# Order inside the input projection: taps of channels 4 to 7 ahead of the first pooling sums on VectorE, four pooling evacuations ahead of four SiLUs on ScalarE

## The chip, the cores and the metric

The kernel runs on all 8 cores of one Trainium2 chip. Each core works through its own two prompt sequences and four sample streams, and the cores exchange nothing. The time is that of the slowest core in device microseconds; less is better.

## The reference

One layer of a streaming encoder, then a final norm. The part that matters here is the input projection and what becomes of its columns:

```
h = rms_norm(x, norm_mix_w) * (1 + sc1) + sh1
u, z, xbc, dt_raw = split(h @ w_in)
# pooling mixer, windows 2, 4, 8, 16, 256 channels each
pooled = (cs[t] - cs[t - w]) / w - u          -> linear map, scale
# SSD mixer
xbc = silu(conv4(xbc) + conv_b);  x, B, C = split(xbc)
y   = ssd_scan(x, softplus(dt_raw + dt_bias), A, B, C) + d_skip * x
y   = group_rms(y * silu(z)) * ssd_norm_w
x   = x + g1 * (concat(pool, y) @ w_out)
x   = x + g2 * (square(relu(norm(x) @ w_ff1 + b1)) @ w_ff2 + b2)
```

A core has 2 sequences of 4096 tokens of 1024 features; the SSD scan goes over 16 heads with a state of 128.

## The kernel before, in words

A core works through 17 tiles: 16 of 512 prompt tokens (8 per sequence) and one of 64 sample tokens. The work is software pipelined: for tile i the kernel runs the output projection, then `proj` of tile i+1, then the MLP of tile i (`ff1`, `ff2`) in 64 slots, among which the SSD scan of tile i+1 is strewn in four pieces of 128 tokens. Each engine has its own program, written by hand; there is no scheduler. What an engine does next is the order in which its program is written, and semaphores (`w.wait_ge`) hold an instruction until its inputs are there. An instruction that waits holds everything behind it on its engine.

In `proj` (TensorE) 28 groups of 8 matmuls follow each other: x0 to x3, u0 to u3, x4 to x7, u4 to u7, then the 32 transposes of the previous tile's second norm (`norm2`), then x8 to x11, z0 to z3, z4 to z7. Here x is the input of the convolution (12 blocks of 128 channels), u that of the pooling mixer (8 blocks), z the gate. The "channels" of the title are such blocks. A group writes one of four PSUM banks, and `proj_free` makes it wait until ScalarE has emptied the group that used that bank four groups before. So x9 waits for the evacuation of u5, z2 for that of x10, and z5 for that of z1.

ScalarE (helper line L740 for every ACTIVATE) empties the banks: `u_evac` (into U, `sb_G`), `x_evac` (a copy into X, `sb_G`, and the scaled start of the convolution into `tst`, 4 buffers used in turn), `z_evac` (SiLU into `sb_zs`). `x_silu(m)` turns the finished convolution in `tst` into XC and waits for VectorE's taps of that block (dv_tap). `x_evac(m)` may write `tst` only when `x_silu(m - 4)` has read it. `square2` and `rstd` make the statistics of the second norm of the tile before.

VectorE: `taps(t, m0)` makes the three other taps of the convolution of two blocks, 6 SCALAR_TENSOR_TENSOR (L1048) from two SBUF operands each. `pool_windows(t, g)` makes the sums of one window, g + 1 additions (L1040) and one SCALAR_TENSOR_TENSOR into `catT`. `scale2` scales the rows of the second norm (4 TENSOR_SCALAR, L1044), and `norm_evac` empties the transposes of that norm (L1045). The scan later begins on VectorE with `ssd_in` (two TENSOR_TENSOR from PSUM into `sb_nbuf`), among the squares of the MLP (L1040, `sb_G`) and the final norm of an older tile (`final`, L1048, `sb_xres`).

GpSimd (L1434): `add_b2` adds a bias row to each of 4 row blocks as soon as `scale2` has read it; `save` copies the ends of U and X for the next tile (L1458 after u7, L1461 after x11); `seg(n, 0)`, the first work of the scan, waits for the last pooling sum of VectorE (dv_pl), and then come squares of the MLP.

```
            if r > 0:
                kind, m0 = P_RUNS[r - 1]
                w.wait_ge(*{"x": ac_acc, "u": ac_u, "z": ac_z}[kind].at(i, m0 + j))
```

Of the kernel before, what the change touches and what calls it, by code (L numbers as in the profile page):

```python
# [101 lines left out]
def build_program():  # L102
# [123 lines left out]
    def bank(k):  # L226
        return PS[k // 2][:, (k % 2) * 512:(k % 2) * 512 + 512]
# [71 lines left out]
    for i in range(-1, NT):  # L299
        t = tiles[max(i, 0)]  # L300
# [428 lines left out]
    def scalar_program(e):  # L729
        w = Eng(e)  # L730

        def act(out, in_, func, bias=None, scale=None, accum=None):
            kw = {}
            if bias is not None:
                kw["bias"] = bias
            if scale is not None:
                kw["scale"] = scale
            if accum is not None:
                kw["accum_out"] = accum
            return e.activation(out=out, in_=in_, func=func, **kw)  # L740
# [64 lines left out]
        def square2(t, b):  # L805
            i = t.i
            if i + 1 < NT:
                w.wait_ge(*pe_n1.at(i + 1, 3))
            else:
                w.wait_ge(*pe_yt.at(i, 3))  # L810
            w.wait_ge(*po_x2.at(i, b))
            w.wait_ge(*po_x2.at(i, t.nb + b))
            ins = act(nbuf[0:t.bs, b, :], xres[0:t.bs, xslot(i, b), :], AF.Square, accum=ss[0:t.bs, 4 + b:5 + b])
            if b == t.nb - 1:
                ins.then_inc(ac_sq2.sem, 1)
# [28 lines left out]
        def x_evac(t, m):  # L844
            i, T, S, L = t.i, t.T, t.S, t.L
            X = X_p if t.p else X_s
            if m == 0:
                w.wait_ge(*dv_sc1.at(i, t.nb - 1))
                if i > 0:
                    w.wait_ge(*po_x2.at(i - 1, 7))  # L850
            w.wait_ge(*pe_xbc.at(i, m))
            src = bank(m % 4)[:, 0:T].rearrange("p (s l) -> p s l", s=S)
            act(X[:, m, :, 3:3 + L], src, AF.Identity)
            if t.last:
                if m == 0 and t.i == 15:
                    w.wait_ge(d_np, 32)
                if m == 0 and not t.p:
                    w.wait_ge(*po_uh.at(i))
                    w.wait_ge(*po_xh.at(i))
                act(xlast[:, m, 0:S, :], src[:, :, L - 3:L], AF.Identity)  # L860
            if m >= 4:
                w.wait_ge(*ac_conv.at(i, m - 4))
            act(tst[:, m % 4, 0:T], bank(m % 4)[:, 0:T], AF.Identity, bias=vecs[:, V_CB + m:V_CB + m + 1],
                scale=vecs[:, V_CW + 36 + m:V_CW + 36 + m + 1]).then_inc(ac_acc.sem, 1)

        def x_silu(t, m):
            i, T = t.i, t.T
            w.wait_ge(*dv_tap.at(i, 3 * (m - m % 2) + 4 + m % 2))
            act(XC[:, m, 0:T], tst[:, m % 4, 0:T], AF.Silu).then_inc(ac_conv.sem, 1)

        def u_evac(t, m):
            i, T, S, L = t.i, t.T, t.S, t.L
            U = U_p if t.p else U_s
            w.wait_ge(*pe_u.at(i, m))
            src = bank(m % 4)[:, 0:T].rearrange("p (s l) -> p s l", s=S)
            ins = act(U[:, m, :, 15:15 + L], src, AF.Identity)
            if t.last:
                ins = act(ulast[:, m, 0:S, :], src[:, :, L - 15:L], AF.Identity)
            ins.then_inc(ac_u.sem, 1)

        def z_evac(t, z):
            i, Q = t.i, t.Q
            b, n = z % 4, z // 4
            w.wait_ge(*pe_z.at(i, z))
            act(zs[0:Q, b, n * 512:(n + 1) * 512], bank(b)[0:Q, :], AF.Silu).then_inc(ac_z.sem, 1)

        def proj(t):
            i, Q = t.i, t.Q
            pr = tiles[i - 1] if i > 0 else None
            for m in range(4):  # L890
                x_evac(t, m)
                if m == 0:
                    w.wait_ge(*dv_dtr.at(i))
                    act(dte[0:Q, :, :], dtr[0:Q, :, :], AF.Exp).then_inc(ac_dte.sem, 1)
                if m == 1:
                    w.wait_ge(*ac_dte.at(i))
                    act(dtt[0:Q, :, :], dte[0:Q, :, :], AF.Ln, bias=epsb[0:Q, 1:2]).then_inc(ac_dtt.sem, 1)
            for m in range(4):
                u_evac(t, m)
                if m == 0:  # L900
                    w.wait_ge(*pe_cum.at(i))
                    act(eall[0:Q, 0:128], bank(5)[0:Q, 0:128], AF.Exp)
                    act(eall[:, 128:192], bank(5)[:, 128:192], AF.Exp).then_inc(ac_eall.sem, 1)
                if pr is not None:
                    square2(pr, m)
            if pr is not None:
                rstd(pr, 4, ac_sq2, ac_ln2, ac_rs2)
            for m in range(4):
                x_silu(t, m)
                x_evac(t, 4 + m)  # L910
            for m in range(4, 8):
                u_evac(t, m)
                x_silu(t, m)
            for m in range(8, 12):
                x_evac(t, m)
                if pr is not None and m in (8, 9):
                    w.wait_ge(dv_wm.sem, 4)
                    norm_evac(pr, h2, wm2, 1, 2 * (m - 8), pe_n2, ac_h2)
            for m in range(4):
                z_evac(t, m)  # L920
                x_silu(t, 8 + m)
            for m in range(4, 8):
                z_evac(t, m)
# [112 lines left out]
    def vector_program(e):  # L1036
        w = Eng(e)

        def tt(out, in0, in1, op):
            return e.tensor_tensor(out=out, in0=in0, in1=in1, op=op)  # L1040
# [114 lines left out]
        def taps(t, m0):  # L1155
            i, T, S, L = t.i, t.T, t.S, t.L
            X = X_p if t.p else X_s
            w.wait_ge(*po_xh.at(i))
            w.wait_ge(*ac_acc.at(i, m0 + 1))
            for k in range(3):  # L1160
                for m in (m0, m0 + 1):
                    if k > 0:
                        w.wait_ge(dv_tap.sem, 36 * i + 3 * m0 + 2 * k - 1 + m - m0)
                    acc = tst[:, m % 4, 0:T].rearrange("p (s l) -> p s l", s=S)
                    stt(acc, X[:, m, :, k:k + L], vecs[:, V_CW + k * 12 + m:V_CW + k * 12 + m + 1], acc,
                        ALU.mult, ALU.add).then_inc(dv_tap.sem, 1)

        def pool_windows(t, g):
            i, S, L, T = t.i, t.S, t.L, t.T
            U = U_p if t.p else U_s  # L1170
            wd = WINDOWS[g]
            W = 15 + L
            k = (0, 2, 5, 9)[g]
            ug = U[:, 2 * g:2 * g + 2, :, :]
            sc = [p[:, 0:2 * S * W].rearrange("p (k s t) -> p k s t", k=2, s=S) for p in PSCR]
            w.wait_ge(*ac_u.at(i, 2 * g + 1))
            w.wait_ge(*po_uh.at(i))
            if i > 1:
                w.wait_ge(*ac_sq3.at(i - 2))
            cur = ug  # L1180
            sh = 1
            n = 0
            while sh < wd:
                dst = sc[n % 2]
                if k > 0:
                    w.wait_ge(*dv_pl.at(i, k - 1))
                tt(dst[:, :, :, 2 * sh - 1:W], cur[:, :, :, 2 * sh - 1:W], cur[:, :, :, sh - 1:W - sh], ALU.add).then_inc(
                    dv_pl.sem, 1)
                k += 1
                cur = dst  # L1190
                sh *= 2
                n += 1
            w.wait_ge(*dv_pl.at(i, k - 1))
            if t.p and t.first:
                w.wait_ge(*po_const.at(0))
                tt(cur[:, :, 0, 15:31], cur[:, :, 0, 15:31], corr[:, g, :].unsqueeze(1).to_broadcast([128, 2, 16]),
                   ALU.mult).then_inc(dv_corr.sem, 1)
                w.wait_ge(*dv_corr.at(t.seq, g))
            stt(catT[:, 2 * g:2 * g + 2, 0:T].rearrange("p k (s l) -> p k s l", s=S), cur[:, :, :, 15:W], 1.0 / wd,
                ug[:, :, :, 15:W], ALU.mult, ALU.subtract).then_inc(dv_pl.sem, 1)  # L1200

        def proj(t):
            pr = tiles[t.i - 1] if t.i > 0 else None
            dt_bias(t)
            taps(t, 0)
            taps(t, 2)
            if pr is not None:
                scale2(pr)
            pool_windows(t, 0)
            taps(t, 4)  # L1210
            taps(t, 6)
            pool_windows(t, 1)
            if pr is not None:
                norm_evac(pr, h2, wm2, 1, pe_n2, dv_h2)
            taps(t, 8)
            taps(t, 10)
            pool_windows(t, 2)
            pool_windows(t, 3)
# [704 lines left out]
```

## Time and profile before

| | us |
|---|---|
| median of 3 runs | 3831.37 |
| lowest and highest of them | 3823.96, 4220.23 |
| the profiled execution | 3822.38 |
| its span, slowest core (core 1) | 3819.3 |
| spans of the 8 cores | 3798.8 to 3819.3 |
| granted TensorE clock, mean of core 1 | 0.971 |

The trace is that of the profiled execution, 3.1 us shorter in span than its own time. From 540 us to 3420 us the tiles repeat with a period of some 214.5 us; the prediction reads tile 5, whose projection starts at 1189 us on core 1. TensorE is PE in the rows, VectorE DVE, ScalarE ACT, GpSimd POOL.

### The profile page before, as it was taken

Reading aid. Unit: us, or ns where it says so; the run is one execution under the profiler, and the core shown is the slowest. Engines: PE = TensorE matmul, PEld = TensorE weight load, DVE = VectorE, ACT = ScalarE, POOL = GpSimd, SP = SyncE. Lnnn points to the kernel's source line nnn. Section 1 sums busy time; section 2 is a strip of 40 time slices with the busy share of each in tenths; the row PEclk is TensorE's granted clock in tenths of the full one; section 3 lists DMA queues with packets and bytes.
Section 4 is the critical chain, followed back from the end, with each engine's and each line's share of the span. In section 5 each row is a group of like instructions: output and inputs, shape, how many; then the busy total and the mean of one; then the engine's idle time right before and its main releaser. Section 6 shows DMA issues by size and latency. Waiting matters only on the chain.

```text
span 3819.3 us, 57631 instructions; the slowest of 8 cores (3798.8 to 3819.3 us)
## 1 busy us (share of the span) xinstructions
PE 3573.6 (94%) x19582; PEld 1691.9 (44%) x19582; DVE 2490.0 (65%) x2639; ACT 1676.5 (44%) x3170; POOL 1718.0 (45%) x1070
## 2 busy tenths in 40 slices
PE   6899999999999999999999999999999999999895
PEld 2334444444444444444444444444444444444442
DVE  2636658495776758495776859585776759585452
ACT  3424345363635445362545445353635445353422
POOL 0213535445463635444372635445363635444332
PEclk8987999999999999999999999999999999999898
DMA  9998744444344544455454545444454544444557
GB/s 244 211 241 206 166 166 166 165 145 177 142 167 156 175 165 170 162 114 181 170 186 162 176 157 176 155 153 163 148 177 155 177 157 175 155 123 172 179 173 258
DMA packets 111304, 655.25 MB, mean 172 GB/s; under 512 B 17998, under 2 KB 18638, under 8 KB 47648
## 3 DMA queue, kind: packets, MB, share of 16 engines
q1 hardware_dynamic: 109100, 627.42, 48.2%
q0 software_dynamic: 1920, 24.15, 4.6%
q8 instruction: 165, 2.70, 0.3%
q14 instruction: 119, 0.97, 0.1%
HBM read 626.60 MB, written 65.85 MB: 181 GB/s over the span
## 4 chain that ended last, share of the span: by engine, by line
PE 70%; DVE 12%; DMA 7%; issue 6%; ACT 4%; SPq 1%; POOL 0%; DVEq 0%; ACTq 0%; POOLq 0%
PE ps L369 68%; DVE sb_nbuf L1044 4%; DMA sb_ring<-wff_b 2%; DMA sb_G<-w_ada_r 2%; DVE sb_SM L1040 2%; DVE sb_G L1040 2%; DVE sb_xres L1048 1%; DVE sb_tst L1048 1%; ACT sb_G L740 1%; ACT sb_h L740 1%; PE ps L438 1%; DMA rows_s<-sb_rows 1%; PE ps L558 1%; PE ps L643 1%; DMA nconv_p<-sb_xlast 1%
## 5 line engine op out<-in xcount | busy, mean ns | idle before, releaser
L369 PE MATMUL ps<-sb_ring,sb_G 128*128 128x512 bf16 (+2 forms) x5248 | 1191.4, 380 | 16.8 <-DMA sb_ring<-wff_b 8.8
L369 PE MATMUL ps<-sb_h,sb_ring 128*128 128x512 bf16 (+1 forms) x4352 | 948.8, 373 | 30.4 <-DMA sb_ring<-wff_b 25.4
L369 PEld LDWEIGHTS ps<-sb_ring,sb_G 128*128 128x128 bf16 (+2 forms) x5248 | 505.9, 98 | 617.9 <-issue 44.6
L1434 POOL TENSOR_TENSOR sb_xres<-sb_xres,sb_tst 128x512 f32<-128x512 f32 x260 | 339.5, 1309 | 724.8 <-DVE sb_tst L1040 724.5
L369 PE MATMUL ps<-sb_G,sb_ring 128*128 128x512 bf16 (+1 forms) x2720 | 596.1, 380 | 59.3 <-ACT sb_G L740 42.6
L369 PEld LDWEIGHTS ps<-sb_h,sb_ring 128*128 128x128 bf16 x4352 | 410.0, 100 | 505.1 <-issue 49.6
L740 ACT ACTIVATE sb_G<-ps,sb_vecs 128x512 bf16<-128x512 f32 (+1 forms) x544 | 360.6, 664 | 568.8 <-PE ps L369 565.0
L1434 POOL TENSOR_TENSOR sb_xres<-sb_xres,sb_rows 128x1024 f32<-128x1024 f32 (+1 forms) x130 | 341.4, 2647 | 305.1 <-DVE sb_nbuf L1044 261.0
L1434 POOL TENSOR_TENSOR sb_G<-sb_G 128x512 bf16<-128x512 bf16 (+1 forms) x272 | 342.6, 1267 | 295.7 <-ACT sb_G L740 295.6
L369 PE MATMUL ps<-sb_ring,sb_catT 128*128 128x512 bf16 (+1 forms) x2080 | 463.5, 384 | 4.7 <-DMA sb_ring<-wout_b 4.7
L1040 DVE TENSOR_TENSOR sb_tst<-ps,sb_rows 128x512 f32<-128x512 f32 x260 | 179.2, 689 | 390.3 <-PE ps L369 384.8
L369 PEld LDWEIGHTS ps<-sb_G,sb_ring 128*128 128x128 bf16 x2720 | 261.2, 101 | 373.4 <-issue 113.8
L1048 DVE SCALAR_TENSOR_TENSOR sb_tst<-sb_G,sb_vecs,sb_tst 128x512 f32<-128x512 bf16 (+1 forms) x612 | 393.1, 716 | 5.9 <-ACT sb_tst L740 5.7
L1040 DVE TENSOR_TENSOR sb_G<-sb_G 128x512 bf16<-128x512 bf16 (+1 forms) x272 | 269.3, 994 | 165.2 <-ACT sb_G L740 164.4
L1434 POOL TENSOR_TENSOR sb_SM<-sb_mask_le,sb_a_t 128x1024 bf16<-128x1024 f32 (+1 forms) x136 | 277.5, 2059 | 216.1 <-DVE sb_catT L1048 192.8
L369 PEld LDWEIGHTS ps<-sb_ring,sb_catT 128*128 128x128 bf16 (+1 forms) x2080 | 205.2, 99 | 252.4 <-issue 27.1
L740 ACT ACTIVATE sb_G<-ps 128x512 bf16<-128x512 f32 (+1 forms) x340 | 198.5, 584 | 171.0 <-PE ps L369 155.4
L740 ACT ACTIVATE sb_nbuf<-sb_ytm 128x512 bf16<-128x512 f32 (+1 forms) x136 | 84.1, 620 | 409.1 <-DVE sb_ytm L1040 409.1
L1040 DVE TENSOR_TENSOR sb_SM<-sb_SM,sb_CBm 128x1024 bf16<-128x1024 bf16 (+1 forms) x136 | 194.6, 1434 | 41.4 <-ACT sb_SM L740 41.0
L1434 POOL TENSOR_TENSOR sb_nbuf<-sb_nbuf,sb_eall 128x1024 bf16<-128x1024 bf16 (+1 forms) x68 | 151.6, 2229 | 155.0 <-DVE sb_nbuf L1040 155.0
L740 ACT ACTIVATE sb_SM<-ps 128x512 bf16<-128x512 f32 (+1 forms) x264 | 148.7, 585 | 151.3 <-PE ps L369 151.1
L740 ACT ACTIVATE sb_XC<-sb_tst 128x512 bf16<-128x512 f32 (+1 forms) x204 | 124.0, 608 | 194.6 <-DVE sb_tst L1048 194.4
(129 smaller groups left out, 3650.7 us busy)
## 6 DMA issues: line engine op xcount, KB each, us to landing
sb_ring<-wff_b SPq DMA_DIRECT2D x272, 1024.0 KB, 4.9
sb_ring<-win_b SPq DMA_DIRECT2D x112, 1024.0 KB, 4.9
sb_ring<-wout_b SPq DMA_DIRECT2D x64, 1024.0 KB, 5.0
sb_xres<-xp SPq DMA_DIRECT2D x64, 512.0 KB, 8.3
y_p<-sb_xres SPq DMA_DIRECT2D x64, 512.0 KB, 8.9
sb_G<-xp SPq DMA_DIRECT2D x60, 512.0 KB, 7.5
sb_G<-w_ada_r SPq DMA_DIRECT2D x16, 1024.0 KB, 23.5
wff_b<-w_ff_r POOLq DMA_DIRECT2D x16, 1024.0 KB, 16.7
```

What stands on the lines that cost most here:

```text
L369: return e.matmul(out, lhsT=lhsT, rhs=rhs, start=(k == 0), stop=(k == n - 1))
L438: ins = e.transpose(out=pt[:, k2 * 512 + b * 128:k2 * 512 + b * 128 + t.bs], in_=nbuf[0:t.bs, b, kc * 128:(kc + 1) * 128], identity=ident_ ...
L558: ins = e.transpose(out=pt[0:Q, kc * 128:(kc + 1) * 128], in_=XC[:, kc, c0:c1], identity=ident_b[:, :])
L643: ins = e.transpose(out=pt[:, kc * Q:(kc + 1) * Q], in_=ynb[0:Q, kc * 128:(kc + 1) * 128], identity=ident_b[0:Q, 0:Q])
L740: return e.activation(out=out, in_=in_, func=func, **kw)
L1040: return e.tensor_tensor(out=out, in0=in0, in1=in1, op=op)
L1044: return e.tensor_scalar(out=out, in0=in0, scalar1=s1, scalar2=None, op0=op0)
L1048: return e.scalar_tensor_tensor(out=out, in0=in0, scalar=scalar, in1=in1, op0=op0, op1=op1)
L1434: return e.tensor_tensor(out=out, in0=in0, in1=in1, op=op)
```

## The change

Two pieces of hand-written order change; no instruction, buffer, semaphore or wait is added or removed, and the loops over tiles are as before.

```diff
@@ scalar_program, proj(t)
             for m in range(4, 8):
                 u_evac(t, m)
-                x_silu(t, m)
             for m in range(8, 12):
+                x_silu(t, m - 4)
                 x_evac(t, m)
@@ vector_program, proj(t)
             if pr is not None:
                 scale2(pr)
-            pool_windows(t, 0)
             taps(t, 4)
             taps(t, 6)
+            pool_windows(t, 0)
             pool_windows(t, 1)
```

On VectorE, in the projection of a tile from 2 on: `sb_tst` are taps, `sb_SM` and `sb_catT` the pooling sums, `sb_nbuf` is `scale2`.

```order
 L1048 SCALAR_TENSOR_TENSOR sb_tst<-sb_G,sb_vecs,sb_tst 128x512 x12
 L1044 TENSOR_SCALAR sb_nbuf<-sb_xres,sb_rsd 128x1024 x4
-L1040 TENSOR_TENSOR sb_SM<-sb_G 128x2x526
-L1048 SCALAR_TENSOR_TENSOR sb_catT<-sb_SM,sb_G 128x1024
-L1048 SCALAR_TENSOR_TENSOR sb_tst<-sb_G,sb_vecs,sb_tst 128x512 x12
+L1048 SCALAR_TENSOR_TENSOR sb_tst<-sb_G,sb_vecs,sb_tst 128x512 x12
+L1040 TENSOR_TENSOR sb_SM<-sb_G 128x2x526
+L1048 SCALAR_TENSOR_TENSOR sb_catT<-sb_SM,sb_G 128x1024
 L1040 TENSOR_TENSOR sb_SM<-sb_G 128x2x526
```

The 12 taps of blocks 4 to 7 now follow `scale2` at once, and the two instructions of window 2 come behind them. Everything behind stands where it stood.

On ScalarE, before: from the evacuation of u4 to that of x8 (`sb_G<-ps` is an evacuation of u or the first half of one of x, `sb_XC` a SiLU, `sb_tst` the second half of an evacuation of x, `sb_h` the norm).

```order
298 L740 ACTIVATE sb_G<-ps 128x512 [waits pe_u]
299 L740 ACTIVATE sb_XC<-sb_tst 128x512 [waits dv_tap]
300 L740 ACTIVATE sb_G<-ps 128x512 [waits pe_u]
301 L740 ACTIVATE sb_XC<-sb_tst 128x512 [waits dv_tap]
302 L740 ACTIVATE sb_G<-ps 128x512 [waits pe_u]
303 L740 ACTIVATE sb_XC<-sb_tst 128x512 [waits dv_tap]
304 L740 ACTIVATE sb_G<-ps 128x512 [waits pe_u]
305 L740 ACTIVATE sb_XC<-sb_tst 128x512 [waits dv_tap]
306 L740 ACTIVATE sb_G<-ps 128x512 [waits pe_xbc]
307 L740 ACTIVATE sb_tst<-ps,sb_vecs 128x512 [waits ac_conv]
```

And after, behind the four evacuations of u and the SiLU of block 4, from the second half of the norm's first evacuation to the first gates:

```order
297 L740 ACTIVATE sb_h<-ps,sb_mod,sb_wm 128x512
298 L740 ACTIVATE sb_XC<-sb_tst 128x512 [waits dv_tap]
299 L740 ACTIVATE sb_G<-ps 128x512 [waits pe_xbc]
300 L740 ACTIVATE sb_tst<-ps,sb_vecs 128x512 [waits ac_conv]
301 L740 ACTIVATE sb_h<-ps,sb_mod,sb_wm 128x512 [waits pe_n2]
302 L740 ACTIVATE sb_h<-ps,sb_mod,sb_wm 128x512
303 L740 ACTIVATE sb_XC<-sb_tst 128x512 [waits dv_tap]
304 L740 ACTIVATE sb_G<-ps 128x512 [waits pe_xbc]
305 L740 ACTIVATE sb_tst<-ps,sb_vecs 128x512 [waits ac_conv]
```

The SiLU of block m - 4 now stands directly ahead of the evacuation of block m that needs its buffer, and no SiLU stands between the evacuations of u4 to u7. The part behind it, in which z0 to z3 alternate with the SiLUs of blocks 8 to 11, is not moved:

```order
309 L740 ACTIVATE sb_zs<-ps 128x512 [waits pe_z]
310 L740 ACTIVATE sb_XC<-sb_tst 128x512 [waits dv_tap]
311 L740 ACTIVATE sb_zs<-ps 128x512 [waits pe_z]
312 L740 ACTIVATE sb_XC<-sb_tst 128x512 [waits dv_tap]
313 L740 ACTIVATE sb_zs<-ps 128x512 [waits pe_z]
```

The evacuation of z1 stays behind the SiLU of block 8. TensorE, GpSimd and the DMA queue on SyncE have the same order before and after.

## Rows read from the trace of the kernel before

**Rows 1.** The page: busy time by engine.

```profile
PE 3573.6 (94%) x19582; PEld 1691.9 (44%) x19582; DVE 2490.0 (65%) x2639; ACT 1676.5 (44%) x3170; POOL 1718.0 (45%) x1070
```

**Rows 2.** Waits, whole span: who <- whom, us in total, times, longest.

```profile
PE ps L369 <- ACT sb_G L740: 45.2, 17, 3.8
```

**Rows 3.** Timeline of PE, tile 5: start, us, what, [idle before <-releaser].

```profile
1219.25 1.89 PE L369 MATMUL ps<-sb_G,sb_ring 128*128 128x512 bf16 x8
1224.58 7.03 PE L369 MATMUL ps<-sb_G,sb_ring 128*128 128x512 bf16 x24 [3.44 <-ACT sb_G L740]
...
1245.57 10.52 PE L369 MATMUL ps<-sb_h,sb_ring 128*128 128x512 bf16 x48
1255.93 0.61 PE L558 MATMUL ps<-sb_ident_b,sb_XC 128*128 128x128 bf16 x8
```

**Rows 4.** Timeline of ACT, tile 5.

```profile
1223.32 0.63 ACT L740 ACTIVATE sb_XC<-sb_tst 128x512 bf16<-128x512 f32 x1 [8.48 <-DVE sb_tst L1048]
...
1229.97 1.46 ACT L740 ACTIVATE sb_h<-ps,sb_mod,sb_wm 128x512 bf16<-128x512 bf16 x2
...
1236.94 0.63 ACT L740 ACTIVATE sb_XC<-sb_tst 128x512 bf16<-128x512 f32 x1 [0.23 <-DVE sb_tst L1048]
1237.47 0.58 ACT L740 ACTIVATE sb_zs<-ps 128x512 bf16<-128x512 f32 x1
...
1241.45 0.58 ACT L740 ACTIVATE sb_zs<-ps 128x512 bf16<-128x512 f32 x1
```

**Rows 5.** Timeline of DVE, tile 5.

```profile
1206.34 6.95 DVE L1044 TENSOR_SCALAR sb_nbuf<-sb_xres,sb_rsd 128x1024 bf16<-128x1024 f32 x4 [3.58 <-ACT sb_rsd L740]
1213.21 3.40 DVE L1040 TENSOR_TENSOR sb_SM<-sb_G 128x1052 f32<-128x1052 bf16 x1
1219.84 8.03 DVE L1048 SCALAR_TENSOR_TENSOR sb_tst<-sb_G,sb_vecs,sb_tst 128x512 f32<-128x512 bf16 x12
1227.80 1.24 DVE L1040 TENSOR_TENSOR sb_SM<-sb_G 128x1052 f32<-128x1052 bf16 x1
...
1233.45 6.71 DVE L1048 SCALAR_TENSOR_TENSOR sb_tst<-sb_G,sb_vecs,sb_tst 128x512 f32<-128x512 bf16 x10
...
1256.65 1.23 DVE L1040 TENSOR_TENSOR sb_nbuf<-ps,sb_dtt 128x1024 bf16<-128x1024 bf16 x1 [0.87 <-PE ps L558]
```

**Rows 6.** Timeline of POOL, tile 5.

```profile
1207.23 11.60 POOL L1434 TENSOR_TENSOR sb_xres<-sb_xres,sb_rows 128x1024 f32<-128x1024 f32 x4 [16.38 <-DVE sb_nbuf L1044]
...
1236.42 6.30 POOL L1461 COPY sb_xhist<-sb_G 128x36 bf16<-128x36 bf16 x1 [7.24 <-ACT sb_tst L740]
1253.56 3.98 POOL L1434 TENSOR_TENSOR sb_SM<-sb_mask_le,sb_a_t 128x1024 bf16<-128x1024 f32 x2 [10.84 <-DVE sb_catT L1048]
```

**Rows 7.** Windows: us, busy PE, PEld, DVE, ACT, POOL, granted clock, DMA, GB/s.

```profile
1224.60:1231.40 6.80, 6.80 (x24) 2.72 (x25) 6.58 (x8) 4.95 (x10) 0.57 (x1) 0.75 0.00 0
...
1255.80:1279.00 23.20, 20.16 (x117) 9.42 (x116) 22.35 (x16) 11.06 (x17) 22.70 (x13) 1.00 0.56 195
...
1440.00:1444.00 4.00, 3.64 (x18) 1.52 (x17) 3.90 (x6) 2.17 (x5) 0.57 (x1) 1.00 0.03 6
```

**Rows 8.** Timeline of PE, in the scan of tile 5.

```profile
1273.83 0.63 PE L369 MATMUL ps<-sb_nbuf,sb_SM 128*128 128x64 bf16 x16 [1.95 <-DVE sb_SM L1040]
1278.99 0.59 PE L369 MATMUL ps<-sb_nbuf,sb_Btm 128*128 128x512 bf16 x2 [1.08 <-DVE sb_ytm L1040]
```

**Rows 9.** Timeline of POOL in the scan of tile 5.

```profile
1286.44 1.04 POOL L1434 TENSOR_TENSOR sb_G<-sb_G 128x512 bf16<-128x512 bf16 x1 [2.55 <-ACT sb_G L740]
```

**Rows 10.** The chain, one stretch of three successive tiles; then a window.

```profile
2589.37 18.60 PE ps L369 x100
...
2803.91 18.60 PE ps L369 x100
...
3018.86 18.60 PE ps L369 x100
...
2997.00:3000.50 3.50, 3.50 (x23) 1.60 (x22) 3.50 (x2) 0.00 (x0) 3.38 (x2) 0.51 0.96 393
```

## Prediction

> **What bounds the kernel now.** I read the page first: PE is busy 94% of the span [rows 1]. That says a matmul kernel with holes, and the list of waits says which: 45.2 us of PE's idle time ended with an evacuation of ScalarE, in 17 places of 3.8 us at most, so about one in a tile [rows 2]. Then one tile in order of time, because a hole that an engine closes again later is worth nothing. In tile 5 PE stands still for 3.44 us ahead of x9 [rows 3]. x9 needs the bank of u5; the evacuation of u5 stands right behind a SiLU of 1223.32 that waited 8.48 us for the taps of block 4 [rows 4]; those taps start only at 1219.84, behind window 2 of the pooling [rows 5]. This is the wait that the change takes out.
>
> The reader should see a second thing in the same rows. VectorE is busy without a gap from 1206.34 (it starts when ScalarE hands over the statistics) until just before 1256.65, where it waits 0.87 us for PE's first transposes of the scan [rows 5]. From there to 1279 it is busy for 22.35 of 23.2 us and GpSimd for 22.70 [rows 7], and PE waits for VectorE twice, 1.95 and 1.08 us [rows 8]. So the tile has a stretch of 73 us in which VectorE's queue sets the pace, and PE may come to each meeting early but cannot pass the last one at 1278.99. Of all that PE gains in the projection, VectorE can use only its 0.87 us of waiting.
>
> **The change, part by part.**
>
> VectorE's order. The taps of blocks 4 to 7 start at 1213.21 instead of 1219.84. The work between `scale2` and window 4 is the same 14 instructions. It takes 14.6 us now, from 1213.21 to 1227.80: 12 taps 8.03 us, and the two of window 2 the other 6.5, where each would take 1.24 as the row of 1227.80 does, when GpSimd is silent [rows 5]. The excess, 4.1 us, is waiting for GpSimd, whose four `add_b2` run from 1207.23 to 1218.83 at 2.90 us each [rows 6]. Which instruction stands there when GpSimd is adding changes; how many of GpSimd's adds VectorE sits through does not: two of them end behind 1213.21. I therefore cost this move at nothing for the end of the block: window 4 still starts at about 1227.8 and the taps of block 8 where they start now. The bounds are one add fewer or one more in VectorE's way, each 2.2 us (the 3.40 of the contended addition less 1.24).
>
> That the taps meet GpSimd at all is not in the trace: they never run beside an add here. The nearest row is the small copy that took 6.30 us, because it was issued while taps ran and ended only when they were over [rows 6]. A run of taps thus keeps GpSimd out. By this row the first tap waits until 1215.5 for the add under way, all twelve follow, and block 4 (its fifth tap, 3.4 us later) is ready near 1218.9. Should the last add come between two taps, as one comes between the two instructions of window 2 today, it is 2.2 us later, 1221.1. The Trainium skill ("SBUF — State Buffer", section "Who interferes with whom") says that a VectorE instruction with two SBUF inputs and a GpSimd instruction that reads SBUF exclude each other, and that whichever issues first goes first. By that, the last add would go between the first and the second tap; the copy's row, where GpSimd asked at 1236.42, ahead of seven of the twelve taps that run from 1233.45 [rows 5], and got in behind all of them, speaks against it for taps.
>
> Either way the end of the block, and with it the sum, stays where it is.
>
> ScalarE's order. u5, u6 and u7 are emptied as soon as PE has written them, by about 1217.9, so x9, x10 and x11 find their banks free: the 3.44 us go. Next in line are the four pairs of SiLU and x evacuation. With block 4 ready at 1218.9 or 1221.1, x8 is through at 1222.3 to 1222.9, one pair of norm evacuations (1.46 us [rows 4]) and a SiLU later x9 at about 1225.9, x10 near 1228.9 and x11 near 1230.6. PE wants these banks for z0 to z3 at 1226.2, 1227.9, 1229.6 and 1231.3 (groups of 8 matmuls at 1.73 us, counted from x8 at 1219.25 [rows 3]). No stall there, by 0.7 us at the closest. These numbers also say what the cover is worth: more than 0.7 us later and z2 or z3 waits.
>
> What is late next is z5. It needs the evacuation of z1, which stands behind the SiLU of block 8, and that one is released by VectorE at 1236.94 [rows 4], a time that does not move because VectorE's queue does not. z1 is emptied at 1237.47 + 0.58 = 1238.05. PE is at z5 at 1219.25 + 9 x 1.727 = 1234.8. So a new hole of 3.2 us (from 1234.95 to 1238.2) replaces the old of 3.44 us, twelve groups later. z5 to z7 take 5.2 us; z7 also needs z3, emptied at 1242.03 [rows 4], so the MLP starts at 1243.9 instead of 1245.57: 1.7 us earlier at full clock.
>
> The clock. After the 3.44 us hole the granted clock is 0.75 over the next 6.8 us [rows 7], which is half of them at 1.2 GHz instead of 2.4, 1.7 us of PE lost. Today that is hidden behind the evacuations of u7 and x10. Behind a 3.2 us hole ahead of z5 nothing hides it: the MLP then starts at 1245.1, 0.5 us earlier than now. Today it falls behind 9 of the 14 holes of this kind (tiles 2 to 15) and not behind that of tile 6, where the window reads 1.00 [rows 7]. I take the same share, two tiles of three.
>
> What reaches the end of the tile. PE's transposes come 1.7 or 0.5 us earlier than 1255.93 [rows 3]. VectorE uses 0.87 or 0.5 of it, and no more. Behind it VectorE and GpSimd, both busy almost all the time [rows 7], take turns; a VectorE that is early enough gets ahead of one turn of GpSimd, the 1.04 us of a square that meets nothing [rows 9]. So the value lies between 0.5 and 1.0; I take 0.8 us a tile. PE, earlier by more than VectorE, stands longer ahead of the 1.95 us meeting, up to 2.7 us, and may lose its clock there. That has a price in [rows 10]: the same stretch is 214.54 us apart from one tile to the next, and 214.95 where the clock fell to 0.51 in this place, 0.41 us more. In a third of the tiles, 0.15 us a tile.
>
> The sum: 0.80 - 0.15 = 0.65 us a tile, for the 15 projections that have a previous tile's second norm in them (tiles 1 to 15). Tile 0 has no `scale2` and the 64-token tile is too short to matter. 15 x 0.65 = 9.8 us. Against the profiled execution's own 3822.4 us that is 3812.6 us; this execution is 1.5 us under the lowest and 9.0 under the median of the runs shown. Forecast: 3813 us, 0.25% less. A measurement of this kernel tells about 2% from no change, 77 us, so this is "no change".
>
> **The rivals.**
>
> (a) The whole hole comes back. If what VectorE does between 1256 and 1279 has slack that the trace hides, or if the taps of block 8 come earlier because the last add of GpSimd finds a place beside instructions that don't meet it (the norm evacuations from PSUM), PE keeps its 3.44 us and 0.15 more ahead of z2: 15 x 3.6 = 54 us, 3768 us. For it: 45.2 us of waits are there [rows 2]. Against: VectorE's gapless queue [rows 5, 7].
>
> (b) Slower. One more hold by GpSimd falls between `scale2` and the taps of block 8, for instance the two copies of `save`, now asked for earlier (x11 is emptied 6 us sooner) and so into VectorE's way instead of behind it. Then VectorE is 2.2 us late for the rest of the tile: z5 waits 5.4 us, the pooling ends 2.2 us later, `seg` on GpSimd with it [rows 6], and PE meets VectorE at 1281.2: 15 x 2.2 = 33 us, 3855 us. It decides from the point where VectorE loses the 0.9 us that it can win. Against: two adds are left to come in either order, and a copy alone is short.
>
> (c) The clock eats it. The drop comes at z5 in every tile and again in the scan: 0.5 - 0.41 = 0.1 us a tile, or with VectorE missing its turn (a turn is 1.0 us) 0.5 us a tile lost: 3821 to 3830 us.
>
> (d) The change doesn't act at all: excluded as an order of instructions, both engines' orders differ in every tile, but a time equal to before cannot be told from the forecast.
>
> **How the numbers follow.** The forecast's case 0.68, (a) 0.13, (b) 0.08, (c) 0.11. The forecast's own bounds are 0 and 1.9 us a tile (nothing, or 0.9 and a turn of GpSimd), 3794 to 3822, to which the scatter of runs seen before, up to 9 us, is added above. The range should leave out no more than two in ten: from 3780, which takes in part of (a) where the hole comes back by half or more, to 3838, which takes in (c). For a gain over 77 us even (a) is too small, and (b) is 0.9%. Chances: faster by over 2% 0.04, within 2% 0.92, slower by over 2% 0.04.
>
> **What would show each step right or wrong.** In PE's timeline the idle 3.44 ahead of x9 is gone, and an idle of about 3.2 us with the releaser ScalarE `sb_zs` stands ahead of z5. ScalarE's wait for taps ahead of block 4 is near 1 to 3 us and not 8.48, and a wait of about 6 us stands ahead of the SiLU of block 8. VectorE's first tap takes about 2.9 us instead of 0.74, one of the two instructions of window 2 is still long, and the taps of block 8 start 14.2 us behind PE's x8 (1233.45 against 1219.25), as now. The 0.87 us ahead of `ssd_in` on VectorE is 0 to 0.4. The period of a tile is 213.5 to 214.5 us. I am wrong if the period falls below 212 us (then VectorE was not the bound, (a)), or if taps of block 8 come later than now by a microsecond or more (b).

## The result, and the profile after

| | before | after |
|---|---|---|
| median, us (15 runs each) | 3831.37 | 3836.83 |
| ratio, with 95% interval | | 1.0032 (1.0022 to 1.0042) |
| granted clock, mean of each core | 0.968 to 0.974 | 0.962 to 0.966 |

The changed kernel is 0.3% slower. The forecast was 0.25% faster, so the sign was wrong, though both lie within the 2% called no change. The medians include executions in a slower state that any kernel on this chip falls into at times (up to 4338 us here); the ratio leaves them out.

The page of after says little: PE is as busy as before, and GpSimd is busy for 108 us less than in [rows 1]. Most of that is the copy of [rows 6], which took 6.30 us in tile 5 and takes 0.22 now (its row stands further below).

```profile
PE 3583.7 (93%) x19582; PEld 1697.8 (44%) x19582; DVE 2485.9 (65%) x2639; ACT 1679.0 (44%) x3170; POOL 1610.0 (42%) x1070
```

The waits of core 1 answer [rows 2]. The 45.2 us behind an evacuation of u (`sb_G`) are down to 2.5; in their place stand 54.7 us behind `sb_zs`, the evacuation of z1.

```profile
ACT sb_XC L740 <- DVE sb_tst L1048: 173.1, 49, 7.1
...
PE ps L369 <- ACT sb_zs L740: 54.7, 15, 4.2
...
PE ps L369 <- DVE sb_SM L1040: 36.3, 14, 3.7
```

In what follows, "the MLP starts" means the first matmul from `sb_h` behind the projection, and "the first y-diag" the first matmuls from `sb_nbuf` and `sb_SM` in a tile: the scan's product within a piece of 128 tokens, for which PE waits for VectorE in [rows 8]. Both are told as microseconds behind the start of the tile's projection.

Tile 5 in PE's timeline, core 1, answers to [rows 3] and [rows 8]. z5 starts 19.25 us behind x8 (1225.57 against 1206.32).

```profile
1175.49 0.95 PE L369 MATMUL ps<-sb_wdt,sb_G 128*128 128x16 bf16 x32
...
1206.32 7.07 PE L369 MATMUL ps<-sb_G,sb_ring 128*128 128x512 bf16 x32
1213.23 8.80 PE L369 MATMUL ps<-sb_ring,sb_G 128*128 128x512 bf16 x40
1225.57 8.22 PE L369 MATMUL ps<-sb_ring,sb_G 128*128 128x512 bf16 x24 [3.55 <-ACT sb_zs L740]
1233.63 10.52 PE L369 MATMUL ps<-sb_h,sb_ring 128*128 128x512 bf16 x48
1243.99 0.61 PE L558 MATMUL ps<-sb_ident_b,sb_XC 128*128 128x128 bf16 x8
...
1263.06 1.01 PE L369 MATMUL ps<-sb_nbuf,sb_SM 128*128 128x64 bf16 x16 [3.13 <-DVE sb_SM L1040]
1263.89 6.13 PE L369 MATMUL ps<-sb_h,sb_ring 128*128 128x512 bf16 x16
```

The four groups of x and the five of z up to z4 follow each other without a gap: the hole at x9 is gone. The next row is the new one, 3.55 us ahead of z5. The 24 matmuls behind it take 8.22 us where 24 at full speed take 5.34 (a row of a run below), and the last 16 of the rows shown take 6.13 us where 16 take 3.62. Both are TensorE at 1.2 GHz for most of the stretch, as the windows say (the granted clock is the seventh figure, after POOL; 0.50 is 1.2 GHz throughout):

```profile
1225.60:1232.40 6.80, 6.80 (x19) 2.44 (x20) 6.59 (x8) 3.68 (x8) 0.00 (x0) 0.57 0.01 2
1262.40:1265.80 3.40, 2.74 (x21) 1.58 (x22) 3.40 (x4) 0.00 (x0) 1.31 (x1) 0.50 0.91 372
```

To compare kernels below I use the period, from the first `sb_wdt` matmul of a tile's projection to that of the next, averaged over the 12 tiles 2 to 6 and 8 to 14 and 8 cores. The tiles 0, 1, 7, 15 and 16 wait for DMAs, and differ by some microseconds from core to core. Before: 214.67 us. After: 216.00 us. 1.33 us for each of the 12 tiles are 16 us, which is what the mean span of the cores grew by between the two traces (15.8 us). The ratio, over other executions too, gives 12 (0.0032 of 3831).

The mean hides several kinds of tile. Where the drop behind z5 is short and none follows, a tile of after takes 213.84 us (tile 2 of core 1), 0.7 less than before:

```profile
578.30 7.03 PE L369 MATMUL ps<-sb_ring,sb_G 128*128 128x512 bf16 x24 [3.54 <-ACT sb_zs L740]
...
612.94 0.63 PE L369 MATMUL ps<-sb_nbuf,sb_SM 128*128 128x64 bf16 x16 [1.48 <-DVE sb_SM L1040]
...
618.10 0.59 PE L369 MATMUL ps<-sb_nbuf,sb_Btm 128*128 128x512 bf16 x2 [1.08 <-DVE sb_ytm L1040]
```

Of the 96 tiles (12 on each of 8 cores) the clock falls behind z5 in 92: in 21 the drop is short, as here (24 matmuls in 7.03 us, the MLP starts at 56.9), and in 71 it is long, as in tile 5 (8.22 us, the MLP starts at 58.0 to 58.2 in most). Of the long ones, 30 have their first y-diag at 85.8 and take 215.0 us; the other 41 have it at 87.6, PE waits 3.1 to 3.2 us there, and the clock falls a second time. Where the second drop is long they take 218.3 (33 tiles, such as tile 5, 1175.49 to 1393.83), and where it is short 216.7 (8 tiles, such as tile 6, whose 16 matmuls behind the first y-diag take 4.50 us):

```profile
1482.23 4.50 PE L369 MATMUL ps<-sb_h,sb_ring 128*128 128x512 bf16 x16
```

In all, the clock falls in the scan in 45 tiles. In the kernel before it fell behind x9 in 65, of which 16 were long, and in the scan in 23.

VectorE and ScalarE in the same tile, the answer to [rows 4] and [rows 5]:

```profile
1208.00 0.63 ACT L740 ACTIVATE sb_XC<-sb_tst 128x512 bf16<-128x512 f32 x1 [2.60 <-DVE sb_tst L1048]
...
1224.31 0.63 ACT L740 ACTIVATE sb_XC<-sb_tst 128x512 bf16<-128x512 f32 x1 [6.33 <-DVE sb_tst L1048]
```

```profile
1193.41 6.96 DVE L1044 TENSOR_SCALAR sb_nbuf<-sb_xres,sb_rsd 128x1024 bf16<-128x1024 f32 x4 [3.59 <-ACT sb_rsd L740]
1200.29 12.25 DVE L1048 SCALAR_TENSOR_TENSOR sb_tst<-sb_G,sb_vecs,sb_tst 128x512 f32<-128x512 bf16 x12
...
1220.83 8.03 DVE L1048 SCALAR_TENSOR_TENSOR sb_tst<-sb_G,sb_vecs,sb_tst 128x512 f32<-128x512 bf16 x12
...
1244.71 1.23 DVE L1040 TENSOR_TENSOR sb_nbuf<-ps,sb_dtt 128x1024 bf16<-128x1024 bf16 x1 [1.55 <-PE ps L558]
```

The taps of block 8 start 14.5 us behind x8 (14.2 before). So VectorE's queue is as long as it was, to 0.3 us; but its wait ahead of the scan has grown to 1.55 us where 0.87 stood, because PE now comes later. ScalarE waits 2.60 us for block 4, where it waited 8.48 [rows 4], and 6.33 us for block 8.

### The profile page after: what moved, and what is told of

It is laid out like the page before. It is cut to its first block, busy times and chain, and to the rows that moved or that the text cites. A ratio compares the mean times of both kernels' runs of the same rounds, so it can differ in the third digit from the quotient of the medians.

```text
span 3834.1 us, 57631 instructions; the slowest of 8 cores (3816.0 to 3834.2 us)
## 1 busy us (share of the span) xinstructions
PE 3583.7 (93%) x19582; PEld 1697.8 (44%) x19582; DVE 2485.9 (65%) x2639; ACT 1679.0 (44%) x3170; POOL 1610.0 (42%) x1070
## 4 chain that ended last, share of the span: by engine, by line
PE 66%; DVE 15%; issue 8%; DMA 7%; ACT 2%; SPq 1%; POOL 0%; DVEq 0%; ACTq 0%; POOLq 0%
PE ps L369 64%; DVE sb_nbuf L1044 4%; DVE sb_tst L1048 3%; DVE sb_SM L1040 3%; DMA sb_ring<-wff_b 2%; DMA sb_G<-w_ada_r 1%; DVE sb_G L1040 1%; DVE sb_xres L1048 1%; DMA sb_G<-w_out_r 1%; DVE sb_nbuf L1040 1%; PE ps L438 1%; PE ps L558 1%; DVE sb_h L1045 1%; DMA rows_s<-sb_rows 1%; PE ps L643 1%
## 5 line engine op out<-in xcount | busy, mean ns | idle before, releaser
L369 PE MATMUL ps<-sb_ring,sb_G 128*128 128x512 bf16 (+2 forms) x5248 | 1226.5, 388 | 63.0 <-ACT sb_zs L740 54.6
L369 PE MATMUL ps<-sb_h,sb_ring 128*128 128x512 bf16 (+1 forms) x4352 | 960.9, 376 | 30.1 <-DMA sb_ring<-wff_b 25.1
L369 PEld LDWEIGHTS ps<-sb_ring,sb_G 128*128 128x128 bf16 (+2 forms) x5248 | 514.9, 100 | 690.1 <-issue 129.3
L369 PE MATMUL ps<-sb_G,sb_ring 128*128 128x512 bf16 (+1 forms) x2720 | 568.8, 370 | 6.8 <-ACT sb_tst L740 4.5
L1048 DVE SCALAR_TENSOR_TENSOR sb_tst<-sb_G,sb_vecs,sb_tst 128x512 f32<-128x512 bf16 (+1 forms) x612 | 460.6, 826 | 6.8 <-ACT sb_tst L740 6.6
L1434 POOL TENSOR_TENSOR sb_xres<-sb_xres,sb_rows 128x1024 f32<-128x1024 f32 (+1 forms) x130 | 332.9, 2580 | 298.3 <-DVE sb_nbuf L1044 257.5
L1040 DVE TENSOR_TENSOR sb_G<-sb_G 128x512 bf16<-128x512 bf16 (+1 forms) x272 | 245.5, 904 | 171.4 <-ACT sb_G L740 170.8
```

The costliest lines, as they stand in the source:

```text
L369: return e.matmul(out, lhsT=lhsT, rhs=rhs, start=(k == 0), stop=(k == n - 1))
L1048: return e.scalar_tensor_tensor(out=out, in0=in0, scalar=scalar, in1=in1, op0=op0, op1=op1)
```

## The experiments

Two theories. Theory 1, the clock: the change moves the hole without making it much shorter, from a place where the lost clock is hidden to one where it is not. Theory 2, VectorE: the reorder makes VectorE late, by GpSimd's adds or by its order. The first is read off the granted clock and the durations of matmuls, the second off VectorE's rows. All ratios are against runs of the kernel before on the same chip. The period is that of one profiled execution; the ratios of the four kernels with an early final norm rest on two to four executions each, and their intervals are wide.

| run | period, us | ratio (95%) |
|---|---|---|
| taps alone | 214.07 | 0.9975 (0.9936 to 1.0014) |
| SiLU order alone | 213.78 | 0.9943 (0.9924 to 0.9963) |
| change, filled ahead of z5 | 214.11 | 0.9972 (0.9959 to 0.9984) |
| change, filled in both places | 213.89 | 0.9991 (0.9954 to 1.0027) |
| before, filled ahead of x8 | 214.63 | 0.9961 (0.9927 to 0.9995) |
| change, window 4 late | 214.06 | 0.9947 (0.9927 to 0.9968) |
| before, final norm early | 211.46 | 0.9889 (0.9841 to 0.9936) |
| SiLU order, final norm early | 209.64 | 0.9794 (0.9744 to 0.9844) |
| change, final norm early | 210.83 | 0.9841 (0.9794 to 0.9888) |
| change, window 4 late, final norm early | 210.18 | 0.9878 (0.9793 to 0.9964) |

**1. The taps alone.**

```diff
-            pool_windows(t, 0)
             taps(t, 4)
             taps(t, 6)
+            pool_windows(t, 0)
```

> VectorE's piece of the change alone (taps of blocks 4 to 7 ahead of window 2), ScalarE as before. Theory 1, the clock: both orders empty u5 in time, so the hole moves from x9 to z5 (about 3.5 us) as in the changed kernel, the granted clock falls behind it and again in the scan where PE waits for the first y-diag, and the time is that of the change: ratio to before 1.002 to 1.004, most tiles 216 to 218.5 us long. Theory 2, VectorE late: taps of block 8 come 0.3 us later than before because of this piece, so all of the loss sits here: ratio 1.003. The two agree here and part at the next run.

Both theories missed. There is no long hole ahead of z5. PE, tile 10, core 1:

```profile
2296.13 3.61 PE L369 MATMUL ps<-sb_G,sb_ring 128*128 128x512 bf16 x16 [1.00 <-ACT sb_G L740]
2300.11 1.89 PE L369 MATMUL ps<-sb_G,sb_ring 128*128 128x512 bf16 x8 [0.36 <-ACT sb_G L740]
...
2304.28 1.89 PE L369 MATMUL ps<-sb_ring,sb_G 128*128 128x512 bf16 x8 [0.56 <-ACT sb_tst L740]
2306.77 5.34 PE L369 MATMUL ps<-sb_ring,sb_G 128*128 128x512 bf16 x24 [0.61 <-ACT sb_tst L740]
2312.45 3.61 PE L369 MATMUL ps<-sb_ring,sb_G 128*128 128x512 bf16 x16 [0.34 <-ACT sb_zs L740]
2316.42 1.89 PE L369 MATMUL ps<-sb_ring,sb_G 128*128 128x512 bf16 x8 [0.36 <-ACT sb_zs L740]
```

With the SiLUs still between the evacuations of u4 to u7, PE is held six times, 3.2 us together. The sum is that of the one hole of after, but no piece is over 1.00 us, and the granted clock over the stretch is 1.00:

```profile
2296.00:2320.00 24.00, 21.65 (x97) 9.16 (x98) 23.25 (x31) 16.23 (x29) 1.12 (x2) 1.00 0.28 95
```

The MLP starts 55.7 us behind the projection's start (57.2 before, 58.0 to 58.2 in most tiles of after). Theory 1 was wrong on where the holes are; that the loss is missing together with the drop in the projection fits what it says of the cost. In the scan PE waits 2.6 us in most tiles and the clock falls in 54 of 96, at a price of 0.4 us (213.8 without, 214.25 with). Theory 2 falls for the taps: they come 0.3 us late here as in after, and the tile is shorter.

**2. The SiLU order alone.**

```diff
             for m in range(4, 8):
                 u_evac(t, m)
-                x_silu(t, m)
             for m in range(8, 12):
+                x_silu(t, m - 4)
                 x_evac(t, m)
```

> ScalarE's piece alone (u4 to u7 emptied ahead of the SiLUs), VectorE as before. Theory 1, the clock: the hole at x9 is gone here too, z5 gets one of about 3.2 us, since block 8's taps end where they did before; the clock falls behind it in most tiles: ratio 1.000 to 1.004. Theory 2, VectorE late: nothing is late on VectorE, so no loss, ratio 0.997 to 1.000, with a period of 213.7 to 214.5 us in every tile.

```profile
2292.88 5.34 PE L369 MATMUL ps<-sb_ring,sb_G 128*128 128x512 bf16 x24 [1.13 <-ACT sb_tst L740]
2299.80 3.61 PE L369 MATMUL ps<-sb_ring,sb_G 128*128 128x512 bf16 x16 [1.58 <-ACT sb_zs L740]
2303.77 1.89 PE L369 MATMUL ps<-sb_ring,sb_G 128*128 128x512 bf16 x8 [0.36 <-ACT sb_zs L740]
```

Block 4 is ready late here, so part of the wait falls ahead of z2 (the first row) and only 1.58 us ahead of z5. No clock is lost in the projection in any of the 96 tiles, and the period is 213.55 us, or 214.0 where the clock falls in the scan. The hole of 3.2 us did not come, so theory 1's place was wrong again. The period is what theory 2 expected; the ratio, 0.9943, is below what either did. It stands for 22 us, of which the 12 tiles give 11; the rest lies in the tiles left out and in the scatter of executions. Each piece alone is a gain of 0.6 to 0.9 us a tile; together they are a loss of 1.3.

**3. Fill the hole.** If the hole itself is the cost, matmuls that do nothing useful in it cost nothing; if it is the clock, they win time. In every tile but the first, 15 matmuls stand ahead of z5 in the changed kernel:

```diff
+                    if kind == "z" and m0 == 4 and j == 1 and i > 0:
+                        w.wait_ge(*dv_h2.at(i - 1, 1))
+                        for _ in range(15):
+                            mm(bank(7)[0:Q, :], h1[:, 0, 0:Q], wt[:, 0, :], 0, 1)
                     proj_free(t, r, j)
```

> The changed kernel with 15 extra matmuls of 512 columns into an unused bank ahead of z5 in every tile but the first (about 3.2 us, as long as the hole there). They change no result. Theory 1, the clock: no drop behind z5, the MLP starts 55.3 to 55.6 us after the projection's start instead of 56.9 to 58.2; PE then waits longer, 2.5 to 3.5 us, at the scan's first y-diag, and may drop there; period 213.7 in tiles without a drop and 216 to 218 with one: ratio to before 0.996 to 1.003. Theory 2: the time depends on VectorE alone and stays at 1.003.

```profile
2318.00:2324.00 6.00, 5.59 (x26) 2.44 (x27) 5.79 (x9) 4.00 (x8) 0.00 (x0) 1.00 0.02 3
...
2351.00:2356.00 5.00, 3.32 (x25) 1.62 (x26) 5.00 (x3) 0.00 (x0) 5.00 (x3) 0.79 0.95 337
```

The clock behind z5 is 1.00, the MLP starts at 55.8 us, and the period falls from 216.00 to 214.11 us, though PE has 3.2 us more work in each tile. The second window is the scan: there PE now waits 2.64 us, and the clock falls in 56 of 96 tiles, as theory 1 said it may. But it cost 0.4 us (214.27 against 213.83), where theory 1 had 2 us or more; the MLP starts 0.2 us behind its bounds.

**4. Fill both.** 12 more matmuls, ahead of the first y-diag of a tile. The wait for VectorE that stood first in `ssd_yd` moves behind them:

```diff
-            w.wait_ge(*dv_mt.at(i, 2 * b + 1))
...
+            if b == 0 and i > 0 and t.p:
+                for _ in range(12):
+                    mm(bank(4)[:, :], ident_b[:, :], XC[:, 0, :], 0, 1)
+            w.wait_ge(*dv_mt.at(i, 2 * b + 1))
```

> As the run before, and 12 more matmuls ahead of the scan's first y-diag (2.6 us), so that PE has no hole over 1 us left. Theory 1, the clock: no drop in the steady tiles at all, first y-diag 0.7 to 1.0 us earlier than in the kernel before (84.5 after the projection's start instead of 85.4), period 213.5 to 213.8 in every steady tile: ratio 0.996 to 0.998, a gain of the size that was forecast. Theory 2: ratio 1.003 as the change.

```profile
2364.81 0.63 PE L369 MATMUL ps<-sb_nbuf,sb_SM 128*128 128x64 bf16 x16
2365.27 3.62 PE L369 MATMUL ps<-sb_h,sb_ring 128*128 128x512 bf16 x16
2370.07 0.59 PE L369 MATMUL ps<-sb_nbuf,sb_Btm 128*128 128x512 bf16 x2 [1.18 <-DVE sb_ytm L1047]
```

No tile of 2 to 6 and 8 to 14 loses its clock, and the period is 213.83 us in nearly all of them. On average (213.89) it is 0.8 us less than before and 2.1 less than after: theory 1's forecast for the tile. The ratio of the whole, 0.9991, misses its 0.996 to 0.998. Tile 1, one of those that wait for DMAs, took 224.0 us here (median of the cores) against 220.7 before, and up to 238.8 on a core. What of that is the fill and what the DMAs, these runs don't tell.

**5. The control.** The same kind of filler in the kernel before, 14 matmuls one group ahead of its hole, in front of x8, which overwrites their results:

```diff
                     proj_free(t, r, j)
+                    if kind == "x" and m0 == 8 and j == 0 and i > 0:
+                        for _ in range(14):
+                            mm(bank(0)[:, 0:T], wt[:, 0, 0:128], h1[:, 0, 0:T], 0, 1)
```

> The kernel before with 14 extra matmuls of 512 columns ahead of x8 (3.0 us, whose results x8 overwrites), in the place of its 3.44 us hole. Theory 1: the drop of the clock behind this hole goes, and the time does not move, since ScalarE's evacuations of u7 to x10 pace PE there either way: period 214.5, ratio 0.998 to 1.001. Theory 2, the drop costs in the kernel before what it costs behind z5: ratio 0.992 to 0.995.

```profile
2305.00:2318.00 13.00, 12.23 (x75) 5.90 (x72) 12.79 (x16) 5.91 (x11) 1.32 (x2) 1.00 0.21 81
```

The hole ahead of x9 is 0.4 us, and the drop of [rows 7] is gone in all 96 tiles. A tile without a drop in the scan takes 214.53 us, to the hundredth what the kernel before takes with a short drop behind x9. So the short drop was free, as theory 1 had it. The long one was not. In the kernel before, 16 of the 96 tiles have it, and leaving out tile 8, the first of a core's second sequence, there are 12, on cores 3, 4 and 6. Their MLP starts at 57.8 instead of 57.2, their first y-diag at 87.3 instead of 85.4, and they take 215.14 us, 0.6 more. Tile 11 of core 4, with a granted clock of 0.59 where [rows 7] has 0.75:

```profile
2512.04 8.08 PE L369 MATMUL ps<-sb_G,sb_ring 128*128 128x512 bf16 x24 [3.42 <-ACT sb_G L740]
...
2563.15 0.63 PE L369 MATMUL ps<-sb_nbuf,sb_SM 128*128 128x64 bf16 x16 [3.07 <-DVE sb_SM L1040]
...
2512.00:2518.80 6.80, 6.76 (x19) 2.59 (x20) 6.58 (x9) 4.94 (x10) 0.57 (x1) 0.59 0.00 0
```

The mean period hardly moves (214.63 against 214.67), because with the filler the clock falls in the scan in 39 tiles instead of 23, at 0.4 us each. The ratio came out at 0.9961, between the ranges of the two theories; the profiled execution, at 3830 us the slowest of those in the ratio, does not show what the others gained.

**6. Is VectorE's queue the bound?** The rival (a) of the prediction. Window 4 of the pooling moves behind the taps of blocks 8 to 11, so that these start at 41.3 us instead of 45.3 and z1 is free sooner:

```diff
             pool_windows(t, 0)
-            pool_windows(t, 1)
...
             taps(t, 10)
+            pool_windows(t, 1)
```

> The changed kernel with window 4 of the pooling moved behind the taps of blocks 8 to 11, so that those taps, the SiLUs behind them and z1 come 3.7 us sooner. PE has no hole over 1 us in the projection: the MLP starts 53.4 to 54 us after the projection's start (57.16 before). Theory 1 (VectorE's queue of some 73 us is the bound, the clock decides the rest): VectorE ends its pooling at 65.3 as before, PE waits 4 to 5 us at the scan's first y-diag and the clock falls there, the period is 213.8 without and 214.3 to 216 with a drop, ratio 0.996 to 1.003. Theory 2, rival (a) of the prediction (PE's holes are the loss): period 211, ratio 0.984 to 0.988.

```profile
2294.76 14.15 PE L369 MATMUL ps<-sb_ring,sb_G 128*128 128x512 bf16 x64
2308.74 10.52 PE L369 MATMUL ps<-sb_h,sb_ring 128*128 128x512 bf16 x48
...
2324.54 0.38 PE L369 MATMUL ps<-sb_SM,sb_mask_gt_b 128*128 128x512 bf16 x1 [2.88 <-POOL sb_SM L1434]
...
2341.72 0.76 PE L369 MATMUL ps<-sb_nbuf,sb_SM 128*128 128x64 bf16 x16 [1.95 <-DVE sb_SM L1040]
```

All eight z groups run as one row of 64 matmuls, and the MLP starts 51.7 us behind the projection's start, 5.4 sooner than in the kernel before. The period is 213.82 us where no drop counts. So 5.4 us of PE turn into 0.7 us of time. PE gives the rest back in the scan: it waits 2.88 us for GpSimd's `seg`, which waits for the end of the pooling, the 8 matmuls behind that take 3.37 us where 8 take 1.89, and it still waits 1.95 us for VectorE. The size of both steps was forecast wrong (the MLP at 53.4 to 54, a single wait of 4 to 5 us), and the ratio, 0.9947, lies between the two ranges. The period decides: 214.06 us, where rival (a) had 211. VectorE's queue is the bound.

**7. Take work out of VectorE's queue.** If the queue is the bound, shortening it must pay on any of the three orders. The four `final` multiplications leave slots 6 to 11 of the scan and go where VectorE stands idle, two behind `scale1`, two between the halves of `dt_bias`:

```diff
                 scale1(n)
+                for b in range(2 if i > 0 else 0):
+                    final(tiles[i - 1], b)
...
+            for b in range(2, 4 if i > 1 else 2):
+                final(tiles[i - 2], b)
             w.wait_ge(*ac_dtt.at(i))
...
-                    if i > 0 and s in FIN_SLOTS:
-                        final(tiles[i - 1], FIN_SLOTS.index(s))
```

> The kernel before with the four final-norm multiplications of an older tile taken out of slots 6 to 11 of the scan and put where VectorE stands idle: two behind scale1, two between the two halves of dt_bias. Theory 1: VectorE's queue ahead of the scan's first y-diag loses 4 x 1.08 us and as many turns of GpSimd; both PE holes in the scan (1.95 and 1.08 us) go, the hole at x9 stays: period 211.3 to 211.8, ratio 0.985 to 0.989. Theory 2 (VectorE's queue in the scan is not the bound): ratio 0.998 to 1.000.

> The same move of the final norm on top of ScalarE's piece of the change. Theory 1: the 1.66 us that PE gains in the projection are no longer eaten in the scan; period 209.7 to 210.3, ratio 0.978 to 0.983. Theory 2: as ScalarE's piece alone, 0.994.

> The same move on top of the whole change. Theory 1: the hole ahead of z5 (3.5 us) and the drop of the clock behind it now count in full, since nothing later waits: the projection is 0.2 us shorter to 1.2 us longer than before, so the period is 211.3 to 212.8, ratio 0.985 to 0.993, and 0.006 to 0.012 behind the run with ScalarE's piece alone. Theory 2: 1.003 as the change.

On the kernel before, VectorE has room for the first two behind `scale1`:

```profile
2223.27 2.49 DVE L1048 SCALAR_TENSOR_TENSOR sb_xres<-sb_xres,sb_rsd,sb_fnwb 128x1024 f32<-128x1024 f32 x2
2226.73 1.90 DVE L1045 TENSOR_SCALAR sb_G<-ps,sb_wm,sb_mod 128x512 bf16<-128x512 bf16 x4 [0.96 <-PE ps L438]
```

The waits of [rows 8] are gone in all three. The hole at x9 stays in the first: its tiles take 211.18 us without a drop behind x9 and with a short one, and 212.0 with a long one (30 of 96). With the SiLU order alone the hole ahead of z5 is at most 1.91 us (tile 10) and no clock is lost in any tile:

```profile
2264.67 3.61 PE L369 MATMUL ps<-sb_ring,sb_G 128*128 128x512 bf16 x16 [1.91 <-ACT sb_zs L740]
```

With the whole change the hole ahead of z5 is 3.54 us in most tiles, and here the clock holds behind it in 30 of 96. Tiles 2 and 3 of core 1, the first with a long drop and the second with none:

```profile
581.90 8.03 PE L369 MATMUL ps<-sb_ring,sb_G 128*128 128x512 bf16 x24 [3.54 <-ACT sb_zs L740]
...
793.88 3.61 PE L369 MATMUL ps<-sb_ring,sb_G 128*128 128x512 bf16 x16 [3.55 <-ACT sb_zs L740]
797.86 1.89 PE L369 MATMUL ps<-sb_ring,sb_G 128*128 128x512 bf16 x8 [0.36 <-ACT sb_zs L740]
```

So this run prices the drop within one kernel, with nothing later to wait for: 209.80 us without, 210.97 with a short one, 212.0 with a long one. And it prices the order by itself: without a drop the whole change is 0.3 us behind the SiLU order alone (209.53 in most tiles).

The periods, 211.46, 209.64 and 210.83 us, are those of theory 1, or a little under (it had 209.7 at least for the second and 211.3 at least for the third, and the ratio of the third, 0.9841, is under its 0.985). The second run, at a ratio of 0.9794, is 2.1% under the kernel before and the best of the study; its interval (0.9744 to 0.9844) does not settle whether it is over 2%.

**8. Both at once.** The change, window 4 late and the final norm early.

> The early final norm of the runs before, on top of the whole change with window 4 behind the taps. Theory 1: PE has no hole over 1 us in the projection (MLP starts at 51.7 us) and none for the final norm in the scan; what is left is the end of the pooling at 65.3 us, which releases GpSimd's seg, so PE waits some 3 us for it at the scan's first segment matmul and runs through from there. Period 208.5 to 209.3 against 209.6 for the early final norm with ScalarE's piece, ratio to before 0.972 to 0.978. Theory 2, VectorE's queue is still full up to the y-diag: 209.6 as that run.

210.18 us, a miss by 0.9 at least, and the ratio of 0.9878 is above the expected 0.978. The wait for `seg` is there as expected:

```profile
2301.50 0.38 PE L369 MATMUL ps<-sb_SM,sb_mask_gt_b 128*128 128x512 bf16 x1 [2.88 <-POOL sb_SM L1436]
```

but where the clock then falls a tile takes 210.5 us, and where it does not 209.4, within 0.2 us of the second run of 7. Here, where PE waits for the end of the pooling, a projection that is 3.8 us faster (the MLP starts at 51.7 instead of 55.5) buys almost nothing. Without the drop that is nearer to theory 2's 209.6 than to theory 1's 208.5 to 209.3.

## Why the prediction was wrong, step by step

- **What bounds the kernel.** Right. VectorE's queue paces the tile: 6 shows 5.4 us of PE turn into 0.7, and 7 shows 3.2 us a tile when the queue alone is cut.
- **VectorE's order costs nothing.** Right to 0.3 us: the taps of block 8 came 14.5 us behind x8 instead of 14.2. But the reading that a run of taps keeps GpSimd out was wrong. The first two taps take 2.84 and 2.8 us:

```profile
1200.29 5.60 DVE L1048 SCALAR_TENSOR_TENSOR sb_tst<-sb_G,sb_vecs,sb_tst 128x512 f32<-128x512 bf16 x2
...
1194.31 11.03 POOL L1434 TENSOR_TENSOR sb_xres<-sb_xres,sb_rows 128x1024 f32<-128x1024 f32 x4 [16.38 <-DVE sb_nbuf L1044]
...
1217.68 0.22 POOL L1461 COPY sb_xhist<-sb_G 128x36 bf16<-128x36 bf16 x1 [11.65 <-ACT sb_tst L740]
```

  and GpSimd's four adds are through at 1205.3, so the last went in between two taps. The Trainium skill ("SBUF — State Buffer", section "Who interferes with whom") has the order of issue decide which of the two blocks. This trace agrees: the first tap was issued 0.5 us behind the third add (1200.29 against 1199.78) and waited for it. The copy's row of [rows 6] did not carry over to an add. Why a copy waits through a run of taps and an add does not stays open.
- **The hole moves from x9 to z5.** Right: forecast 3.2 us, measured 3.54.
- **The clock.** This is the step that failed. The forecast took a drop in two tiles of three at 1.7 us of PE, "the MLP then starts at 1245.1, 0.5 us earlier than now". For the short drop that holds nearly: the MLP starts 0.2 us earlier than before, and the tile takes 213.84 us. But short drops came in 21 tiles of 96 and long ones in 71. A long one makes z5 to z7 take 8.2 us, 2.9 over the 5.34 of a run at full clock, and the MLP starts 0.9 to 1.0 us later than before. The kernel before had the long drop too, in 12 steady tiles on cores 3, 4 and 6 at 0.6 us each (5); the share and the price were read from core 1, which has it in tile 8 alone. The hole had grown only from 3.44 to 3.54. Why the drop is so much more often long behind z5 than behind x9 stays open.
- **What follows from 1.0 us.** The forecast had VectorE ahead of one turn of GpSimd. In 41 tiles it fell behind one: `ssd_in` came 0.9 to 1.0 us later, and the first y-diag 2.2 us later (87.6 in most, against 85.4). PE then waited 3.1 us there, and the clock fell a second time in all 41, where the forecast had a third of the tiles at 0.41 us. Tile 5 with both lasted 218.3 us against 214.5. Tile 6, with a late y-diag and a short second drop, lasted 216.7: so 2.2 us are the late y-diag, and 1.6 the longer second drop.
- **The gain.** The term of 0.80 us was of the right size: with the clock kept (4) the tile takes 213.89 us against 214.67, 0.78 less. The clock term, 0.15 us, was 2.1.
- **Rival (c)** named the mechanism, at 3821 to 3830 us and a chance of 0.11. It priced each drop as the short one behind x9 and the 0.41 us in the scan, and so came out too low. That the measured time lies within the stated range, 3780 to 3838 us, is owed to the width left for rival (c) and for scatter, and not to the sum.

## What to carry to other kernels

A drop of TensorE's clock that costs nothing where it is must be priced anew when a change moves the hole in front of it. The price is that of the matmuls behind it, less the slack that follows: here a short drop (1.2 us of PE) vanished in VectorE's slack and a long one (2.2 us) did not. Read the drop on every core, as one core's trace can show only the cheap kind. Two reorders that each break up or shorten a wait can together gather it into one long hole: six waits with 3.2 us together cost no clock in the projection, and one of 3.5 made the matmuls behind it 2.9 us slower. When one engine's queue paces a stretch, take work out of that queue first; here four instructions moved into its idle time were worth 1.1%, and the reorder of the bank evacuations was then worth 1.8 us a tile, where it had been worth 0.9.

## What the runs showed of the hardware

The granted clock fell to 1.2 GHz in 65 of 96 tiles behind a hole of 3.44 us ahead of x9, and behind one of 3.54 (more in some) ahead of z5 in 92 of 96; with the final norm early it fell there in 66 of 96. It never fell behind the 1.58 or 1.91 us of the same place. In the scan of the kernel before it fell behind 1.95 us in 23 of 76 tiles and behind 3.1 us in none of 12; in the same place of the changed kernel it fell behind 3.1 us in all of 41. So the length of the hole alone does not decide here; what else does stays open. The slow stretch was not of one length either: 24 matmuls behind the same hole took 7.03 us in tile 2 and 8.22 in tile 5 (5.34 at full clock). And 15 matmuls whose result nobody reads shortened a tile by 1.9 us.
